# A four-layer three-mixer transformer step on eight cores: mixer A's values two steps at a time, later affines in the head, earlier bias tables, and one wide copy of the value banks in mixers B and C

**Profiler page.** One profiled execution on the slowest core, in us unless ns is written; L12 is line 12 of the kernel. 1 busy time (PEld: TensorE's weight loads), 2 busy tenths in 40 slices (PEclk: granted clock), 3 DMA queues, 4 the chain that ended last, 5 costly groups with the idle time before them and its releaser, 6 DMA issues.

```text
span 3323.6 us, 50568 instructions; the slowest of 8 cores (3317.3 to 3323.6 us)
## 1 busy us (share of the span) xinstructions
PE 3034.3 (91%) x17216; PEld 1298.1 (39%) x17216; DVE 1412.5 (43%) x2190; ACT 1770.5 (53%) x2267; POOL 157.3 (5%) x274
## 2 busy tenths in 40 slices
PE   2888989999988898999989899999998889999998
PEld 0333334444433333444433333444443333344443
DVE  0555344442255543444135554444305554444422
ACT  2587873341267887243137888524205878833421
POOL 0000000000000000000000000000000000000000
PEclk9998999999999999999999999999999989999999
DMA  8343253444353324444436234343443622234442
GB/s 168 91 84 53 61 107 58 78 74 75 70 120 63 63 63 83 77 77 77 77 73 123 52 72 85 64 83 67 76 77 83 110 50 64 56 55 75 75 76 76
DMA packets 77203, 258.38 MB, mean 78 GB/s; under 512 B 17568, under 2 KB 27424, under 8 KB 58016
## 3 DMA queue, kind: packets, MB, share of 16 engines
q0 software_dynamic: 47968, 207.18, 36.2%
q1 hardware_dynamic: 28992, 47.97, 4.1%
HBM read 420.33 MB, written 41.94 MB: 139 GB/s over the span
## 4 chain that ended last, share of the span: by engine, by line
PE 78%; DVE 7%; ACT 6%; issue 6%; DMA 2%; SPq 1%; ACTq 0%; DVEq 0%; POOL 0%; POOLq 0%
PE psall L839 13%; PE psall L826 12%; PE psall L688 10%; PE psall L776 10%; PE psall L647 6%; PE psall L746 6%; PE psall L786 5%; PE psall L810 3%; PE psall L582 2%; PE psall L694 2%; PE psall L757 2%; PE psall L642 2%; ACT pring L949 2%; DMA xT_s<-xT 1%; SPq L1504 1%
## 5 line engine op out<-in xcount | busy, mean ns | idle before, releaser
L949 ACT ACTIVATE pring<-psall,sm_s 128x1024 bf16<-128x1024 f32 x864 | 945.7, 1113 | 196.4 <-PE psall L647 190.6
L688 PE MATMUL psall<-pring,arena 128*128 128x256 bf16 (+1 forms) x2560 | 525.6, 322 | 56.9 <-DVE raw L1196 29.8
L826 PE MATMUL psall<-hT_s,wring 128*128 128x512 bf16 x2048 | 456.2, 385 | 14.1 <-ACT hT_s L891 13.8
L839 PE MATMUL psall<-arena,wring 128*128 128x512 bf16 x2048 | 452.5, 379 | 0.0
L776 PE MATMUL psall<-hT_s,wring 128*128 128x512 bf16 x1536 | 362.8, 379 | 6.8 <-ACT rf L1037 6.8
L874 ACT ACTIVATE sqb<-xT_s 128x512 bf16<-128x512 f32 x144 | 89.7, 626 | 500.2 <-DVE xT_s L1360 444.0
L647 PE MATMUL psall<-arena 64*128 64x256 bf16 (+1 forms) x2560 | 345.9, 322 | 5.1 <-ACT pring L949 4.8
L688 PEld LDWEIGHTS psall<-pring,arena 128*128 128x128 bf16 x2560 | 227.6, 100 | 263.7 <-issue 148.4
L1037 ACT ACTIVATE rf<-psall,sm_s 128x512 f32<-128x512 f32 x192 | 131.5, 687 | 349.0 <-PE psall L776 349.0
L826 PEld LDWEIGHTS psall<-hT_s,wring 128*128 128x128 bf16 x2048 | 202.6, 99 | 265.7 <-issue 32.6
L839 PEld LDWEIGHTS psall<-arena,wring 128*128 128x128 bf16 x2048 | 200.4, 98 | 241.7
(11 more groups left out here) (117 smaller groups left out, 2687.8 us busy)
## 6 DMA issues: line engine op xcount, KB each, us to landing
wring<-w_ff POOLq DMA_DIRECT2D x64, 1024.0 KB, 8.9
wring<-w_mod POOLq DMA_DIRECT2D x48, 1024.0 KB, 10.5
wring<-w_gb POOLq DMA_DIRECT2D x48, 768.0 KB, 7.5
wring<-w_qkv POOLq DMA_DIRECT2D x28, 1024.0 KB, 9.1
nv<-stage SPq DMA_DIRECT2D x72, 256.0 KB, 2.1
nkT<-stage SPq DMA_DIRECT2D x72, 256.0 KB, 2.1
wring<-w_o POOLq DMA_DIRECT2D x8, 1024.0 KB, 8.7
nf<-rbx POOLq DMA_DIRECT2D x16, 448.0 KB, 7.6
```

What stands on the lines that cost most here:

```text
L688: mm = pe.matmul(ps[:, 4 + x, q0:q0 + n], v, pring[:, i % NP, x, o:o + n], start=st.first, stop=stop)
L826: mm = pe.matmul(bank(("F", l, j, h)), wv[:, k, j % 4 * 128:(j % 4 + 1) * 128], hT[:, k, h * 512:(h + 1) * 512], start=k == 0, stop=k == 7)
L839: mm = pe.matmul(bank(("E", l, c, h)), wv[:, j, :], arena[:, j * 1024 + h * 512:j * 1024 + (h + 1) * 512], start=j == 0, stop=j == 31)
L949: act.activation(out=pring[:, i % NP, :, :], in_=ps[:, 2 * (i % 2):2 * (i % 2) + 2, :], func=AF.Exp, bias=smc("mb", st.col), scale=0.125). ...
```

**Starting point.**

| | before |
|---|---|
| median of 3 runs | 3325.24 us (3324.36 to 3325.45) |
| profiled execution: time, span of the slowest core | 3324.64 us, 3323.6 us |
| spans of the eight cores | 3317.3 to 3323.6 us, mean granted clock 0.974 to 0.976 |
| TensorE busy | 3034.3 us, 91% |
| ScalarE, VectorE busy | 1770.5 us (53%), 1412.5 us (43%) |
| chain that ended last | PE 78%, DVE 7%, ACT 6%, issue 6%, DMA 2% |
| TensorE waiting for a bias table (L642 <- DMA nf<-rbx) | 8.1 us, 3 times, longest 3.6 us |
| layer 1, mixer A, 957 to 1077 us: PE busy, ACT busy | 106.6 us, 96.6 us of 120 |
| the same stretch, granted clock of its six slices of 20 us | 1.00, 1.00, 0.91, 1.00, 0.91, 0.83 |

**Computes.**

```python
for l in range(DEPTH):                                   # DEPTH = 4, D_MODEL = 1024, D_FF = 4096
    h = rmsnorm(x, g_norm1[l]) * (1 + m[1]) + m[0]       # m: modulation of the layer, from c
    qa, ka, va, qb, kb, vb, qc, kc, vc, gates = project(h, w_in[l], b_gate[l])
    qa, ka = rope(qa), rope(ka)                          # context tokens: no rotary
    qb, kb = rope(rmsnorm(qb, g_qnorm[l])), rope(rmsnorm(kb, g_knorm[l]))
    oa = diff_attention(qa, cat(ka, cache_a_k), cat(va, cache_a_v), lam, lam_init, g_subln[l])
    ob = gqa_attention(qb, cat(kb, cache_b_k), cat(vb, cache_b_v))
    oc = neighbourhood_attention(qc, kc, vc, cache_c_k, cache_c_v, rel_bias[l])
    x = x + m[2] * ((g0 * (oa @ w_ba) + g1 * (ob @ w_bb) + g2 * (oc @ w_bc)) @ w_o)
    h2 = rmsnorm(x, g_norm2[l]) * (1 + m[4]) + m[3]
    x = x + m[5] * (square(relu(h2 @ w1)) @ w2)
y = rmsnorm(x, g_final)                                  # also returned: every layer's new k and v

def diff_attention(q, k, v, lam, lam_init, g_subln):     # two softmax maps share one v of 128 columns
    o = softmax(q1 k1^T) v - lam * softmax(q2 k2^T) v
    return rmsnorm(o, g_subln) * (1 - lam_init)
```

**Patch.** Values and sums of mixer A are computed for two steps together, at the place of the second one, instead of step by step. In the head ScalarE applies each affine one tile later and copies each rotated key tile two tiles later rather than one. Bias tables 2 and 3 are issued ahead of gate weights. In mixers B and C VectorE copies both value banks in full with one instruction; TensorE then waits for that copy alone, ScalarE takes its logarithms from the copy, and the product at the end of a unit becomes two instructions of 64 rows. In all mixers the copy of a unit comes first in VectorE's order for its step, ahead of masks and of the fills' work.

```diff
@@ -166,7 +166,11 @@
     for i, st in enumerate(STEPS):
-        plan[i + LAG + (1 if st.first else 0)].append(i)
+        if st.mix == "A":
+            if i % 2 == 1:
+                plan[i + LAG] += [i - 1, i]
+        else:
+            plan[i + LAG + (1 if st.first else 0)].append(i)
     return plan
...
@@ -557,7 +561,6 @@
                 pe.wait_ge(RAW.sem, RAW.at(l - 1, "C", 7))
-                pe.wait_ge(LND.sem, LND.at("den", l - 1, "C", 7))
             pe.matmul(ps[:, 4 + i % 2, :], permb[:, :], tmpb[:, i % 2, :], start=True, stop=True).then_inc(
...
@@ -662,10 +665,10 @@
                         pe.wait_ge(RAW.sem, RAW.at(l, mix, g - 1))
-                        pe.wait_ge(LND.sem, LND.at("den", l, mix, g - 1))
+                        if mix == "A":
+                            pe.wait_ge(LND.sem, LND.at("den", l, mix, g - 1))
                     elif mix != "A":
                         pe.wait_ge(RAW.sem, RAW.at(l, "A" if mix == "B" else "B", 7))
-                        pe.wait_ge(LND.sem, LND.at("den", l, "A" if mix == "B" else "B", 7))
                     else:
...
@@ -923,10 +926,10 @@
                         act_rstd(act, l, 0, 1)
-                    for k in XN_AT.get(tile, ()):
+                    for k in XN_AT[tile - 1] if 3 <= tile < 8 else ():
                         act_affine(act, l, 0, k, 1)
-                    if tile:
-                        act_k_copy(act, l, tile - 1)
+                    if tile >= 2:
+                        act_k_copy(act, l, tile - 2)
                     tile += 1
...
@@ -940,6 +943,9 @@
                                    func=AF.Identity).then_inc(EVA.sem, EVA.done(name))
+                if n == ("V", "A", 3):
+                    for k in XN_AT[7]:
+                        act_affine(act, l, 0, k, 1)
...
@@ -952,7 +958,10 @@
             r = rs[:, 0 if mix == "A" else g % 2, :]
-            act.wait_ge(PVD.sem, PVD.at(l, UNIT_END[(mix, g)]))
+            if mix == "A":
+                act.wait_ge(PVD.sem, PVD.at(l, UNIT_END[(mix, g)]))
+            else:
+                act.wait_ge(RAW.sem, RAW.at(l, mix, g))
             if mix == "A" and g:
...
@@ -964,8 +973,8 @@
             else:
-                act.activation(out=r[0:64, :], in_=ps[64:128, 4, :], func=AF.Ln)
-                act.activation(out=r[64:128, :], in_=ps[0:64, 5, :], func=AF.Ln).then_inc(
+                act.activation(out=r[0:64, :], in_=raw[64:128, 0, :], func=AF.Ln)
+                act.activation(out=r[64:128, :], in_=raw[0:64, 1, :], func=AF.Ln).then_inc(
                     LND.sem, LND.done(("den", l, mix, g)))
...
@@ -1192,9 +1201,10 @@
             else:
-                dve.tensor_copy(out=raw[0:64, g % 2, :], in_=ps[0:64, 4, :])
-                dve.tensor_copy(out=raw[64:128, g % 2, :], in_=ps[64:128, 5, :]).then_inc(
-                    RAW.sem, RAW.done((l, mix, g)))
+                before = (mix, g - 1) if g else ("A" if mix == "B" else "B", 7)
+                dve.wait_ge(LND.sem, LND.at("den", l, *before))
+                dve.wait_ge(AND.sem, AND.at("o", l, *before))
+                dve.tensor_copy(out=raw[:, :, :], in_=ps[:, 4:6, :]).then_inc(RAW.sem, RAW.done((l, mix, g)))
...
@@ -1228,8 +1238,10 @@
             dve.wait_ge(RAW.sem, RAW.at(l, mix, g))
-            dve.tensor_tensor(out=OT((4 if mix == "B" else 8) + g // 2, c0, c1), in0=raw[:, g % 2, :],
-                              in1=rs[:, g % 2, :], op=ALU.mult).then_inc(AND.sem, AND.done(("o", l, mix, g)))
+            o = OT((4 if mix == "B" else 8) + g // 2, c0, c1)
+            dve.tensor_tensor(out=o[0:64, :], in0=raw[0:64, 0, :], in1=rs[0:64, g % 2, :], op=ALU.mult)
+            dve.tensor_tensor(out=o[64:128, :], in0=raw[64:128, 1, :], in1=rs[64:128, g % 2, :],
+                              op=ALU.mult).then_inc(AND.sem, AND.done(("o", l, mix, g)))
...
@@ -1312,6 +1324,9 @@
             for n in range(NS + 6):
+                for mix, g in UNITS:
+                    if n == DONE_AT[(mix, g)]:
+                        dve_unit_copy(dve, l, mix, g)
                 if n < NS and STEPS[n].mask is not None:
...
@@ -1331,10 +1346,9 @@
                         dve_unit_out(dve, l, mix, g)
-                    if n == e:
-                        dve_unit_copy(dve, l, mix, g)
         def dve_merge(dve, l):
+            dve.wait_ge(AND.sem, AND.at("o", l, "C", 7))
             for n, (c, h, br) in enumerate(MERGE):
...
@@ -1492,8 +1506,10 @@
                     pool_bias(pool, l, 1)
-                if b[0] == "g" and b[2] == 0 and b[3] < 2:
-                    pool_bias(pool, l, 2 + b[3])
+                if b == ("g", DEPTH - 1, 0, 0) or b[0] == "mod" and l and b[2] == 0:
+                    pool_bias(pool, l if b[0] == "g" else l - 1, 2)
+                if b == ("g", l, 0, 1 if l == DEPTH - 1 else 0):
+                    pool_bias(pool, l, 3)
...
```

**After the run.** The kernel needs nearly the same time, 0.16% less.

| | before | after |
|---|---|---|
| median, us | 3324.91 (lowest 3321.23) | 3319.49 (lowest 3316.68) |
| ratio after to before | | 0.9984, 95% interval 0.9976 to 0.9991 |
| profiled execution: time, span of the slowest core, us | 3324.64, 3323.6 | 3320.72, 3319.7 |
| TensorE, ScalarE, VectorE busy, us | 3034.3, 1770.5, 1412.5 | 3003.9, 1772.1, 1442.9 |
| mean granted clock of that core | 0.974 | 0.978 |

The change made the kernel 5.4 us faster, where 85 us were forecast.

A forecast was written before the change was run, and what follows sets the result against it. TensorE, busy 91% of the span, was taken to bound the kernel; 30 + 18 + 10 + 19 + 6 + 7 = 90 us, of which 85 were kept, gave 3240 us, range 3195 to 3295 us.

The forecast's parts named there:

- 18 us less: Mixers B and C, unit turns: copy first in VectorE's order, TensorE waits for no logarithm; 18 of 29.8 us waited come off.
- that warning: Slower case, 3340 us, chance 0.05: mixer A's score bursts make TensorE wait for exponentials; VectorE's work behind the copy delays fills.
- The head: Head: affine and key copy one tile later stop blocking ScalarE's evictions; 30 of 47.0 us waited come off.
- The copy first in VectorE's order: Mixer A, unit turns: TensorE's 24.3 us wait for the copy shrinks; 10 us come off, all on TensorE's path.
- Pairing mixer A's steps: Mixer A: each pair loses three seams of 0.1 us; 0.12 us counted above ScalarE's floor, 160 pairs, 19 us.
- Bias tables: Earlier bias tables give 6 of the 8.1 us waited for them.
- The clock: Mixer A: fewer long gaps leave the granted clock higher, where it fell to 0.83; an estimated 7 us.

**Why the prediction was wrong.**

**The main cause.** The prediction said that in mixers B and C TensorE would no longer wait for a logarithm and would have its banks back sooner, for 18 us less, all on TensorE's path. The first half came true: the 29.8 us of waits for the copies vanished. But B, C and the merge together became 51 us longer. The failed step is the one the prediction did not take: it did not follow the logarithm itself, and put its new wait at nothing. Before, VectorE's two narrow copies and ScalarE's two logarithms read PSUM side by side. Now the logarithm reads the wide copy, so it starts 1.2 us of copy later, and everything behind it in ScalarE's order starts later too, first of all the next exponential. ScalarE waited 94.9 us for that copy at 64 unit ends, TensorE's waits for exponentials rose from 4.8 to 83.8 us, and mixer B grew from 497 to 541 us. With the narrow copies and the logarithms from PSUM put back, and all other parts kept, B took 497 us, C 356 instead of 397, the merge 488 instead of 496, and the kernel 3254 us instead of 3319, or 3231 us in the one execution in which no core lost time in an MLP. So the wide copy, with what hangs on it, cost some 93 us in these three stages. With the wide copy kept and only the logarithm, the reciprocal and the product moved one step later, behind one more exponential, the kernel took 3263 us, 3248 at its lowest, and the three stages won back 71 of the 93 us. What makes up the other 22 us was not taken apart; some 5 us of them lie in the merge, behind the last unit of C, where no exponential is left to put ahead. The wide copy alone, on the kernel before, made it 4.1% slower.

The queue rule is the Trainium skill's, page "PSUM — Partial Sum Buffer", section "Engine vs sequencer instructions": ScalarE's and VectorE's queues are strictly first in, first out. The trace agrees: ScalarE stood idle for 1.31 us in front of the logarithm while the scores for the next exponential were already in PSUM. The same page, section "PSUM bank collisions raise a hardware error", says that two engines must not access the same bank in the same quarter of the partitions at once, even to read. The narrow copies keep to it: VectorE took 64 rows of each bank and left the other 64 to the logarithms, and with them put back a copy ran from 1891.36 to 1892.04 us and a logarithm on the same bank from 1891.57 us on. A wide copy beside logarithms from PSUM would break that rule; it was not tried.

**Why the sum did not show it.** In layer 2's mixer B ScalarE was busy 106.6 of 124.3 us before the change. Its idle time in front of exponentials lay there in 32 pieces of at most 0.6 us, 11.1 us in all, and a stop of 1.3 us at one place does not fit into such pieces: that stage grew by 11.7 us. TensorE's idle time grew by 8 us of it, and its busy time by 3.6 us, as its granted clock fell from 0.99 to 0.95. The prediction named ScalarE as the danger, but in mixer A, by way of bursts of scores, and not in B and C by way of the logarithm's source. The other half of that warning, that the copy ahead of VectorE's other work delays the fills, was right in mixer A.

**The head: right mechanism, too small.** Forecast were 30 us, from affines and key copies one tile later; the wait of 47.0 us for evictions fell to 0.8 us and the head became 49.8 us shorter. That is the median of the cores. On the slowest core it was 46.7 us: TensorE was idle for 40 us less, and its busy time fell from 189 to 183 us, at a granted clock of 1.00 instead of 0.97.

**The copy first in VectorE's order.** The unit's copy ahead of masks and fills was forecast to take 10 us off mixer A. TensorE's wait for A's copies did fall from 24.3 to 8.8 us, but the fills' evictions now stand behind a copy that itself waits for the last values, and A was 11 us longer for it: with A's copy alone put back last, A took 543 us instead of 554 and the kernel 3308.8 us. In B and C the same place helped: with every copy last these two were 62 us longer, because the logarithm then waited 134 us instead of 95. That is the gain with a logarithm that waits for the copy.

**Pairing mixer A's steps.** Forecast were 19 us, from three seams of 0.1 us a pair, of which 0.12 us was to be left above ScalarE's floor. With steps single again A took 558 us against 554, so pairing brought 4.5 us. With the copies last A took 541 to 543 us paired, against 553 to 559 us in two kernels with single steps; but the head and the bias tables differ between them too, so those 10 to 18 us are not shown to be the pairing's alone. The seams were saved: on one core TensorE was busy 463 of mixer A's 554 us with pairs and 494 of 560 us with single steps, 31 us less or 0.19 us a pair. The step that failed is that this time lies on the path: TensorE's idle time in A rose from 66 to 91 us. Its waits for the squares that ScalarE makes of a unit's result rose from 10.5 to 21.7 us, and those for exponentials from 4.5 to 13.6 us. Where no fill stands between two scores, the second can end up waiting. The timeline of after in mixer A shows one such place, 0.63 us:

```profile
1782.48 1.02 PE L691 MATMUL psall<-pring,arena 128*128 128x512 bf16 x4
1783.43 0.62 PE L697 MATMUL psall<-pring,ones 128*64 128x512 bf16 x4
1783.99 0.39 PE L650 MATMUL psall<-arena 64*128 64x512 bf16 x2
1785.01 0.39 PE L650 MATMUL psall<-arena 64*128 64x256 bf16 x4 [0.63 <-ACT pring L955]
```

The Trainium skill, page "TensorEngine Tiling (Array Packing)", section "Key Properties", says that a change of the tiling mode drains TensorE. The seam seen here agrees: two matmuls of values last 0.53 us up to the sums and four last 0.95, so each change of mode that is saved is worth about 0.1 us.

**Bias tables and clock.** The 8.1 us of waits for bias tables are gone, as forecast. Mixer C as a whole stayed at 397 us, since it lost to the wide copy what it gained from the tables and from the copy's place together. With the narrow copies put back it took 356 us: of the waits before, 22.9 us for copies and 8.1 us for tables were gone, and TensorE was busy 340 instead of 353 us, at a granted clock of 1.00 in all four layers against 0.93 to 0.98. So without the logarithm's wait the copy's place would have brought more in C than the 18 us forecast for B and C, and in B nothing (497 us either way). The clock was to give 7 us back in mixer A; the granted clock of the slowest core rose only from 0.974 to 0.978, while with the narrow copies put back it was 0.983 to 0.985 on the six cores without the loss in an MLP.

**The account.** By stages, against the kernel before: head -50 us; mixer C -41 us from the copy's earlier place and the tables; the wide copy +93 us in B, C and the merge; in A -10 us with pairs and the copy last, and +11 us from putting that copy first. Together that is 3 us more, and outside these stages the kernel became 5 us shorter, for a reason left open. That the sum came out near nothing is chance, as the terms have separate causes. The same change with narrow copies took 3254 us, inside the range forecast for the whole.

**What to carry to other kernels.**

When a reader is moved from the source to a copy of it, follow the reader's engine, not only the engine that the copy sets free: with a strict order, everything behind that reader moves back by the length of the copy. Before counting such a gain, ask which instruction stands next on that engine and who waits for it, and if it is the scarce one, put the reader behind it. A wait that vanishes from the list is a gain only if the stage becomes shorter; compare the stages' lengths, not the waits.

**What the runs showed that was not expected.**

- One copy of 128x1024 takes 1225 ns, the two copies of 64x512 take 682 and 695 ns. The wide form saves 0.15 us of VectorE's time at a unit's end, but its product in two halves takes 679 + 689 ns where one of 128x512 took 688. So VectorE's busy time rose from 1412.5 to 1442.9 us, and ScalarE lost 1.3 us or more at each unit's end.
- With the logarithm waiting for it, the place of a 1.2 us copy in VectorE's order is worth 43 us in mixer C over four layers, where masks that wait for exponentials stand ahead of it, and 19 us in B.
